# Attention of a two-block kernel: the first query tile's products in high and low parts, with fillers and one split reordered

**Profiler page.** How to read it: one execution, slowest core, us unless ns; L and a number is a source line. 1 busy time by engine, 2 the same in 40 slices (tenths; PEclk the granted TensorE clock), 3 DMA queues, 4 the chain that set the end, 5 groups by cost and what they waited for, 6 DMA issues and landing times.

```text
span 856.5 us, 13404 instructions
## 1 busy us (share of the span) xinstructions
PE 846.5 (99%) x4897; PEld 745.7 (87%) x4897; DVE 680.2 (79%) x975; ACT 543.7 (63%) x749; POOL 43.5 (5%) x59
## 2 busy tenths in 40 slices
PE   8999999999999999999999999999999999999997
PEld 8988888888888888889888888889999898888886
DVE  6899878878867798888887886787987876776764
ACT  6855756657565666576656656568988674555533
POOL 1000100000000041310000000000010100000000
PEclk9999999999999999999999999999999999999999
DMA  7654345575654353224666655435464046545511
GB/s 277 228 194 153 146 173 173 220 247 201 226 203 166 130 199 144 99 99 161 232 222 256 227 200 199 148 143 201 142 244 156 1 152 242 218 181 213 220 50 50
DMA packets 22909, 152.82 MB, mean 178 GB/s; under 512 B 2608, under 2 KB 2736, under 8 KB 5712
## 3 DMA queue, kind: packets, MB, share of 16 engines
q1 hardware_dynamic: 22176, 149.45, 47.8%
q0 software_dynamic: 544, 2.49, 0.9%
q10 hardware_dynamic: 144, 0.26, 0.1%
HBM read 151.14 MB, written 1.05 MB: 178 GB/s over the span
## 4 chain that ended last, share of the span: by engine, by line
PE 91%; DVE 4%; DMA 2%; ACT 1%; issue 1%; POOL 0%; DVEq 0%; ACTq 0%; SPq 0%; POOLq 0%
PE ring L1844 36%; PE acc L1908 29%; PE ring L1893 10%; PE ring L1855 3%; PE acc L2131 2%; PE ring L1979 1%; PE ring L1874 1%; DVE w_lo L1033 1%; PE ring L2113 1%; PE ring L2301 1%; PE acc L1802 1%; DMA raw<-in_stream_dram 1%; DVE cacc L1359 0%; PE ring L2198 0%; PE acc L1928 0%
## 5 line engine op out<-in xcount | busy, mean ns | idle before, releaser
L1033 DVE TENSOR_TENSOR w_lo<-raw,w_hi 128x2048 fp32r<-128x2048 f32 (+1 forms) x145 | 317.9, 2198 | 5.7 <-ACT w_hi L530 5.7
L530 ACT ACTIVATE w_hi<-raw 128x2048 fp32r<-128x2048 f32 (+1 forms) x146 | 266.9, 1841 | 52.7 <-DMA raw<-in_stream_dram 50.2
L1844 PE MATMUL ring<-hh,w_hi 128*128 128x512 f32 x944 | 223.9, 390 | 0.0
L1844 PEld LDWEIGHTS ring<-hh,w_hi 128*128 128x128 f32 x944 | 175.2, 188 | 35.1
L1844 PEld LDWEIGHTS ring<-hh,w_lo 128*128 128x128 f32 x944 | 117.4, 192 | 2.5
L1844 PE MATMUL ring<-hh,w_lo 128*128 128x256 f32 x944 | 118.3, 283 | 0.0
L1908 PE MATMUL acc<-w_hi,a_hi 128*128 128x512 f32 x264 | 103.6, 392 | 0.2
L1908 PE MATMUL acc<-w_lo,a_hi 128*128 128x512 f32 x264 | 102.8, 390 | 0.0
L1908 PE MATMUL acc<-w_hi,a_lo 128*128 128x512 f32 x264 | 102.8, 389 | 0.0
L1151 DVE TENSOR_TENSOR usum<-ring,usum 128x512 f32<-128x512 f32 x65 | 44.7, 688 | 55.0 <-ACT usum L535 55.0
L1893 PE MATMUL ring<-hh,w_hi 128*128 128x256 f32 x480 | 87.8, 285 | 0.0
(11 more groups left out here) (262 smaller groups left out, 978.1 us busy)
## 6 DMA issues: line engine op xcount, KB each, us to landing
raw<-in_stream_dram SPq DMA_DIRECT2D x134, 1024.0 KB, 4.8
raw<-in_stream_dram SPq DMA_DIRECT2D x12, 512.0 KB, 3.9
gatew<-in_gatew_dram POOLq DMA_DIRECT2D x4, 384.0 KB, 4.7
x<-in_x_dram SPq DMA_DIRECT2D x2, 512.0 KB, 3.7
out_dram<-xn SPq DMA_DIRECT2D x3, 256.0 KB, 2.3
row<-in_row_dram POOLq DMA_DIRECT2D x1, 640.0 KB, 4.6
gup_raw<-in_gup_dram SPq DMA_DIRECT2D x3, 128.0 KB, 10.8
par<-in_par_dram SPq DMA_DIRECT2D x1, 274.0 KB, 4.5
```

Source lines behind the costliest of these rows:

```text
L530: nc.scalar.activation(w_hi[:, u % RING, 0:n], raw[:, u % RAW, 0:n], ACT.Copy).then_inc(hi_split, 1)
L1033: nc.vector.tensor_tensor(w_lo[:, u % RING, 0:n], raw[:, u % RAW, 0:n], w_hi[:, u % RING, 0:n].bitcast(f32), ALU.subtract).then_inc(lo_spl ...
L1844: last = nc.tensor.matmul(into, w_parts[part][:, u % RING, lo:lo + P], moving(kc), start=(n, kc) == (0, 0), stop=(n, kc) == (1, KC - 1), s ...
```

**Old kernel.**

| what | value |
|---|---|
| time, median of 3 runs | 860.08 us (859.45 to 860.78) |
| time of the profiled execution | 858.31 us |
| its span | 856.5 us |
| TensorE busy | 846.5 us (99%) |
| VectorE busy | 680.2 us (79%) |
| ScalarE busy | 543.7 us (63%) |
| GpSimd busy | 43.5 us (5%) |
| granted TensorE clock, mean | 0.999 |

**Task.**

```python
def attn_mixer(h, w_qkv, q_norm, k_norm, w_out, cos, sin):
    proj = h @ w_qkv
    q, k, v = jnp.split(proj, [1024, 1280], axis=-1)
    q = apply_rope(rmsnorm(q, q_norm), cos, sin)
    k = apply_rope(rmsnorm(k, k_norm), cos, sin)
...
    def block(q_blk):                       # 128 queries
        s = jnp.einsum('bkgqd,bksd->bkgqs', q_blk, k) * scale
        p = jax.nn.softmax(s, axis=-1)
        return jnp.einsum('bkgqs,bksd->bkgqd', p, v)
    o = lax.map(block, qb)
...
    return o @ w_out
```

**Patch.** The scores and head products of the first tile are made of three products of parts as well. So the turned queries of tile 0 are split into high (ScalarE) and low (VectorE) in place of one copy on VectorE, the turned probabilities of pairs 0 to 3 get a low part on VectorE beside the copy on ScalarE, and the parts of keys and values are made earlier. The order of the fillers on TensorE and of some work on VectorE is another, and the low split of the weight unit `U_AO + 3` is made in two halves at two places.

```diff
 GpSimd:
             rms(16, T * KV_HEADS, HD)
-            pool.wait_ge(head_sumsq, 2)
-            rms(0, Q_HEADS, HD, by=HD)
             pool.wait_ge(kv_hi_ready, 1)
-            nc.gpsimd.tensor_tensor(kT_lo[:, :, :], kT2[:, :, :], kT_hi[:, :, :].bitcast(f32), ALU.subtract).then_inc(kv_split, 1)
+            nc.gpsimd.tensor_tensor(v_lo[:, :, :], kv[:, :, KV_HEADS * HD:2 * KV_HEADS * HD], v_hi[:, :, :].bitcast(f32),
+                                    ALU.subtract).then_inc(kv_split, 1)
             pool.wait_ge(kv_hi_ready, 2)
...
+            nc.gpsimd.tensor_tensor(kT_lo[:, :, :], kT2[:, :, :], kT_hi[:, :, :].bitcast(f32), ALU.subtract).then_inc(kv_split, 1)
+            for t in range(T):
+                pool.wait_ge(head_sumsq, t + 2)
+                rms(Q_HEADS * t, Q_HEADS, HD, by=HD)
 ScalarE:
+            nc.scalar.activation(v_hi[:, :, :], kv[:, :, KV_HEADS * HD:2 * KV_HEADS * HD], ACT.Copy).then_inc(kv_hi_ready, 1)
             squares(0, 1)
...
             squares(0, 0)
+            act.wait_ge(kT_taken, 1)
+            nc.scalar.activation(kT_hi[:, :, :], kT2[:, :, :], ACT.Copy).then_inc(kv_hi_ready, 1)
+            queries_high(0, 0)
             split(U_AO + 2)
             split(U_AO + 3)
+            queries_high(0, 1)
             exps2(0)
...
             taken(2)
-            nc.scalar.activation(kT_hi[:, :, :], kT2[:, :, :], ACT.Copy).then_inc(kv_hi_ready, 1)
             taken(3)
             heads_high(2)
-            nc.scalar.activation(v_hi[:, :, :], kv[:, :, KV_HEADS * HD:2 * KV_HEADS * HD], ACT.Copy).then_inc(kv_hi_ready, 1)
             heads_high(3)
 VectorE:
             q_rotated(0, 0)
             q_rotated(0, 1)
+            queries_low(0, 0)
             q_sums(0)
-            q_taken(0)
             maxima(0)
             maxima(1)
-            q_taken(1)
+            queries_low(0, 1)
             normalised(0)
             maxima(2)
             normalised(1)
+            probs_low(0)
             maxima(3)
+            probs_low(1)
             normalised(2)
+            normalised(3)
             heads_low(0)
             heads_low(1)
-            normalised(3)
+            probs_low(2)
+            probs_low(3)
             split(U_AO + 2)
             heads_low(2)
+            split_half(U_AO + 3, 0)
             heads_low(3)
             q_rotated(1, 0)
             q_rotated(1, 1)
-            queries_low(0)
+            queries_low(1, 0)
             q_sums(1)
-            queries_low(1)
-            split(U_AO + 3)
+            queries_low(1, 1)
+            split_half(U_AO + 3, 1)
             maxima(4)
 TensorE, scores (the head products in the same way):
-                if n == PAIRS:
+                if n == 0:
                     pe.wait_ge(kv_split, 2)
...
-                    if t == 0:
-                        last = nc.tensor.matmul(into, qT2[:, h, 0:P], kT2[:, h // GROUP, :], start=True, stop=True, skip_group_check=True)
-                        continue
                     for m, (a, c) in enumerate(PARTS):
                         last = nc.tensor.matmul(into, (qT_hi, qT_lo)[a][:, h, :], (kT_hi, kT_lo)[c][:, h // GROUP, :],
                                                 start=m == 0, stop=m == 2, skip_group_check=True)
 TensorE, order:
             pv(0)
             pv(1)
+            q_unit(1, 3, (0,), (0,))
             p_turned(2)
-            q_unit(1, 3, (0,))
+            q_unit(1, 3, (0,), (1,))
             p_turned(3)
+            q_unit(1, 3, (1,), (0,))
             pv(2)
-            q_unit(1, 3, (1,), (0,))
             pv(3)
             q_unit(1, 3, (1,), (1,))
             project_heads(0, 0)
```

More of the change, by code:

```diff
@@ L267, in two_block_kernel @@
         qT_parts = put("qT_parts", [P, Q_HEADS, S], f32r, at=stage_at)
-        qT_lo, qT_hi = qT_parts[:, :, 0:P], qT_parts[:, :, P:2 * P]
+        qT_hi, qT_lo = qT_parts[:, :, 0:P], qT_parts[:, :, P:2 * P]
         v_hi = put("v_hi", [P, T, KV_HEADS * HD], f32r, at=gup_at)
@@ L496, in _ @@
             rms(16, T * KV_HEADS, HD)
-            pool.wait_ge(head_sumsq, 2)
-            rms(0, Q_HEADS, HD, by=HD)
             pool.wait_ge(kv_hi_ready, 1)
-            nc.gpsimd.tensor_tensor(kT_lo[:, :, :], kT2[:, :, :], kT_hi[:, :, :].bitcast(f32), ALU.subtract).then_inc(kv_split, 1)
-            pool.wait_ge(kv_hi_ready, 2)
             nc.gpsimd.tensor_tensor(v_lo[:, :, :], kv[:, :, KV_HEADS * HD:2 * KV_HEADS * HD], v_hi[:, :, :].bitcast(f32),
                                     ALU.subtract).then_inc(kv_split, 1)
-            pool.wait_ge(head_sumsq, T + 1)
-            rms(Q_HEADS, Q_HEADS, HD, by=HD)
+            pool.wait_ge(kv_hi_ready, 2)
+            nc.gpsimd.tensor_tensor(kT_lo[:, :, :], kT2[:, :, :], kT_hi[:, :, :].bitcast(f32), ALU.subtract).then_inc(kv_split, 1)
+            for t in range(T):
+                pool.wait_ge(head_sumsq, t + 2)
+                rms(Q_HEADS * t, Q_HEADS, HD, by=HD)
             rms_of_x("ffn1")
@@ L770, in taken, with queries_high @@
                 act.wait_ge(probs_turned, n + 1)
[L771 to L779, removed]
+                nc.scalar.activation(pt_hi[:, n % 2, :, :], ring[:, TURNED_BANKS[n % 2], :].rearrange("p (k s) -> p k s", k=2),
+                                     ACT.Copy).then_inc(pt_hi_ready, 1)
+            def queries_high(t, b):
+                act.wait_ge(q_turned, 2 * t + b + 1)
                 nc.scalar.activation(qT_hi[:, 4 * b:4 * b + 4, :], ring[:, TURNED_BANKS[b], :].rearrange("p (h s) -> p h s", h=4),
@@ L811, in _ @@
             squares(1, 0)
-            queries_high(0)
-            queries_high(1)
+            queries_high(1, 0)
+            queries_high(1, 1)
             split(U_AO + 4)
@@ L1475, in q_sums, with queries_low @@
                                         op=ALU.add).then_inc(head_sumsq, 1)
[L1477 to L1485, removed]
+            def queries_low(t, b):
+                dve.wait_ge(qT_hi_ready, 2 * t + b + 1)
                 nc.vector.tensor_tensor(qT_lo[:, 4 * b:4 * b + 4, :], ring[:, TURNED_BANKS[b], :].rearrange("p (h s) -> p h s", h=4),
-                                        qT_hi[:, 4 * b:4 * b + 4, :].bitcast(f32), ALU.subtract).then_inc((qT_front, qT_taken)[b], 1)
+                                        qT_hi[:, 4 * b:4 * b + 4, :].bitcast(f32), ALU.subtract).then_inc(qT_front if (t, b) == (1, 0) else qT_taken, 1)
             def probs_low(n):
-                dve.wait_ge(pt_hi_ready, n - PAIRS + 1)
+                dve.wait_ge(pt_hi_ready, n + 1)
                 nc.vector.tensor_tensor(pt_lo[:, n % 2, :, :], two(TURNED_BANKS[n % 2]), pt_hi[:, n % 2, :, :].bitcast(f32),
@@ L2214, in pv @@
                 for kc in range(T):
[L2215 to L2218, removed]
                     for m, (a, c) in enumerate(PARTS):
```

**Estimate beforehand.** The prediction took TensorE, busy 99% of the span and fed by VectorE and ScalarE, to set the end: 1.2 us less TensorE work, about 1.7 us of new waits for VectorE, net +0.5 us, 860.6 us, range 858.7 to 862.5.

**After the run.** The edit hardly moved the run time (+0.21%).

| | before | changed |
|---|---|---|
| time, median of 20 runs each | 859.57 us | 861.20 us |
| ratio, 95% interval | | 1.0021 (1.0014 to 1.0027) |
| span of the profiled execution | 856.5 us | 859.2 us |
| TensorE busy | 846.5 us | 846.9 us (99%) |
| VectorE busy | 680.2 us | 683.7 us (80%) |

A forecast was written before the change was run, and what follows sets the result against it.

The forecast's parts named there:

- TensorE saves 1.24 us: First tile's scores and heads: sixteen products in parts instead of float32, 0.078 us less each, 1.24 us off TensorE's path.
- VectorE's work before the second tile's rotation grows by 3.5 us: Four low parts of probabilities, 2.4 us, plus a half split of about 1.1 us; rotation expected 1 to 2 us later.
- The half of another weight unit's split is only moved: VectorE, ahead of the second tile's rotation: the half split is moved, so 1.1 us comes back before that tile's maxima.
- The first exponentials come 0.5 us later: ScalarE: high queries of the second bank push the first exponentials back by about 0.5 us, an estimate.
- New waits of 1.7 us: TensorE in the attention: new waits for VectorE of about 1.7 us against 1.2 us less work, net +0.5 us.
- within 0.2%: Whole kernel: the forecast case that the time changes by no more than 0.2%, chance 0.65.
- slower: Whole kernel: the forecast case of a loss beyond 0.2%, chance 0.22; its strongest way, VectorE without slack, gave 862.6 us.

**Why the prediction held in kind, and where its size was off.**

The main cause: the change gives TensorE less to do and VectorE more, in a stretch where VectorE has little to spare. VectorE's four low parts of the first tile's probabilities, 0.61 us each, push everything behind them back, and TensorE waits for it, and the head products wait for the low parts themselves. With only these four operations taken out, and TensorE's products left as the change has them, the attention (from the first turning of the keys to the first turning of the next layer) took 50.07 us, against 51.91 in the changed kernel and 50.17 before: the whole loss is gone.

Point by point:

- *TensorE saves 1.24 us (16 products, 0.43 to 0.35 us each).* The price was right: four products of scores took 1.42 us, against 1.72 for four float32 products. But the head products didn't bring it in: four of them took 1.70 us, since they waited for their low probabilities, and 1.42 with these taken out. The prediction had the low probabilities only as work of VectorE, not as something that the head products wait for; this is 0.56 us over the eight. The saving is real where nothing is waited for: with the low probabilities away, head products in parts made the attention 0.44 us shorter than float32 ones (50.07 against 50.51 us; by the price it would be 8 x 0.078 = 0.62). With GpSimd's subtractions taken out and the half split undone as well, the attention was 0.58 us shorter than before. Two waits for the exponentials are left there, of 0.48 and 0.47 us, against one of 0.43 before.
- *VectorE's work before the second tile's rotation grows by 3.5 us, and the rotation starts 1 to 2 us later.* The mechanism was right, the size too small: it started at 353.23 us in place of 350.41, and 0.26 us of this was there when the attention began, so 2.6 us later. With GpSimd's two subtractions taken out it started 2.0 us later, at the end of what was forecast, so the miss is about what these subtractions did. The full low split of a weight unit, which had run in a wait, stood behind the low probabilities and held the low head part for which the projection waits; TensorE stood idle for 0.86 us up to 351.90.
- *The half of another weight unit's split is only moved, 1.1 us comes back before the second tile's maxima.* Right: the maxima started at 360.66 in place of 358.91, 1.5 us later after the 0.26, so 1.1 of the 2.6 came back. With this split put back whole at its old place the attention was only 0.24 us shorter, since the maxima stayed where they were and the wait went over to the exponentials.
- *The first exponentials come 0.5 us later, through ScalarE's high queries.* The size was right for that cause, but another one came on top: they started at 338.37 in place of 337.29 us, so 0.8 after the 0.26. They waited for VectorE's bias, which waited 1.06 us for GpSimd's roots of the norms, whose sums came late; the low queries that the third scores wait for stand on VectorE behind the same bias. One cause of that the prediction left out: GpSimd's early subtractions slowed VectorE beside them, the scaling of the keys by 1.1 us and a sum of the rotation by 0.4. With both subtractions taken out the attention took 51.37 us, 0.54 less. The exponentials then followed straight behind ScalarE's high queries and came 0.4 us later than before, so the 0.5 that the prediction named was the next limit, not the first.
- *New waits of 1.7 us, net +0.5 us, 860.6 us.* This is the term that was mis-sized, and the prediction doesn't add it up from its parts. The attention grew by 1.74 us although by the price TensorE's work fell by 1.24, so the waits grew by about 3.0 us, an estimate from these two numbers. What the 1.7 had left out are the head products' waits for their low parts (0.56 us) and the delay by GpSimd's subtractions (0.54 us), which together are near the size of the miss. In order, and net of what TensorE saved up to there: the third scores came 0.8 us late, the projection another 0.7, the second tile's part another 0.2.

The measured loss is 1.8 us (ratio 1.0021, interval 1.0014 to 1.0027), more than three times the 0.5 that was forecast, at the border between "within 0.2%" and "slower". That 861.20 us is so near 860.6 is in part luck: the forecast started from 860.08 us, the median of three runs, and twenty runs gave 859.57.

The single effects don't add up: 1.84 us without the low probabilities, 0.54 without the subtractions, 0.24 with the split whole, but 51.91 - 49.59 = 2.32 us without all three. They lie on the same chain of VectorE, and what one gives, another wait partly takes.

VectorE and GpSimd held each other up in both orders. The key scaling on VectorE, issued behind GpSimd's subtraction (325.94 to 327.51 us), ended at 327.79 and took 1.53 us in place of 0.42. And before the change GpSimd's subtraction of the keys, issued 0.08 us behind the start of a low split of VectorE that kept its 2.29 us, took 3.37 us, in place of 1.31 in the changed kernel. The Trainium skill, "SBUF — State Buffer", section "Who interferes with whom", states that a VectorE instruction with two SBUF inputs contends with a GpSimd instruction that reads SBUF, that the port pair which they share is an exclusive lock, and that the order of issue decides which of the two blocks. The trace agrees with it in these two cases.

Left open: how much of the late third scores is due to the low queries standing ahead of the sums of squares on VectorE. The sums started 1.6 us late, and the low queries are 0.6 us of this, but their place wasn't tried alone. Nor was another place of the full split, or the new order of TensorE's fillers, but the whole loss went with the fillers left in their new order, so this order alone isn't the cause.

**What to carry to other kernels.**

A cheaper form of a product is worth what the engine that makes its operands can bear: before moving a float32 product to three products of parts, add up the work of the splitting engine between the two points where its results are awaited, against its idle time there, and ask whether each low part is there when its product starts. Work that an engine did inside a wait, like the full split here, delays others as soon as something is put ahead of it. And an engine that is 5% busy isn't free: where it works beside VectorE it can lengthen VectorE's operations, here by 1.1 us.

**What the runs showed of the hardware.**

A float32 product of 128x128 by 256 columns took 0.43 us, one of the parts' products 0.118 us (twelve in 1.41 us), so that three of them are 18% cheaper than one float32 product; the trace lists each float32 product as two instructions. A GpSimd subtraction of 128x512 took 1.3 us where VectorE left it alone and 3.4 us beside a low split, and lengthened a VectorE operation with both inputs in SBUF from 0.42 to 1.53 us when it came first.
